# The first groups of an input projection are reordered: two groups of differential attention ahead of the small group, weight loads woven into the load of x

## The diff under test

The order of the groups was: small, then eight of differential attention. It becomes two groups of attention (PA0), the small one (PS), two of attention (PA1), and four in a loop (PA). x is loaded in eight parts instead of four, and each part is followed by one weight unit of the first group. On PE the transposes of x, all 32 of them ahead of the first multiplication before, are now done two parts ahead and then one part (four transposes) behind each of the first six units. The norm's weight is loaded and transposed alone; the convolution's rows are transposed behind the last attention group. The short operations on the small group's output are spread over the units of PA1.

```diff
-X_LOADS = 4
+X_LOADS = 8
+X_COLS = D_MODEL // X_LOADS
...
-EARLY_UNITS = {5: (0,), 7: (1, 2, 3)}
-PS = Part(0, 0, 1, FULL_UNITS, 1)
-PA = PS.next(4, 2 * FULL_UNITS, 2)
+PA0 = Part(0, 0, 1, 2 * FULL_UNITS, 2)
+PS = PA0.next(1, FULL_UNITS, 1)
+PA1 = PS.next(1, 2 * FULL_UNITS, 2)
+PA = PA1.next(2, 2 * FULL_UNITS, 2)
...
+        x_banks = [M[1], M[2], M[3], stream[1][0], stream[1][1], M[0], M[1], M[2]]
...
+            sp.dma_start(rows_g[:, :], pre_norm_g[0].rearrange("(b d) -> b d", d=P)).then_inc(g_landed, 16)
+            for u in range(FULL_UNITS):
+                load_x(u)
+                load_first(u)
+            sp.dma_start(rows[0:32, :], ml_conv_w[0].rearrange("j (b d) -> (j b) d", d=P)).then_inc(rows_landed, 16)
+            sp.dma_start(rows[32:40, :], ml_conv_b[0].rearrange("(b d) -> b d", d=P)).then_inc(rows_landed, 16)
+            load_group(FULL_UNITS, PA0, 0, FULL_UNITS, w_in_d, COL_A + GROUP)
...
+            for u in range(FULL_UNITS):
                 load_small(u)
+            for g in range(2):
+                load_group(FULL_UNITS, PA1, 0, g * FULL_UNITS, w_in_d, COL_A + (2 + g) * GROUP)
...
             for b in range(8):
                 act.wait_ge(x_turned, b + 1)
                 for k in range(2 * b, 2 * b + 2):
-                    nc.scalar.activation(xhi[:, k, :], banks[b][:, (k % 2) * SEQ:(k % 2 + 1) * SEQ], ACT.Copy,
+                    nc.scalar.activation(xhi[:, k, :], x_banks[b][:, (k % 2) * SEQ:(k % 2 + 1) * SEQ], ACT.Copy,
                                          scale=cols[:, 40 + k:41 + k]).then_inc(xhi_ready, 1)
-                for u in EARLY_UNITS.get(b, ()):
-                    round_unit(PS, 0, u - AHEAD)
+                round_unit(PA0, 0, b - AHEAD)
...
+            for u in range(FULL_UNITS - AHEAD, FULL_UNITS):
+                round_unit(PA0, 0, u)
+                if u in (5, 6):
+                    square_x(u - 5)
             act.wait_ge(msx_ready, 1)
             nc.scalar.activation(rstdx, rstdx, ACT.Sqrt).then_inc(stdx_ready, 1)
+            act.wait_ge(rstdx_ready, 2)
+            take_da(PA0, 0, 0, 0)
...
-            for b in range(8):
+            for b in range(2):
                 turn_x(b)
-
-            pe.wait_ge(xlo_ready, 4)
             for u in range(FULL_UNITS):
                 pe.wait_ge(xlo_ready, UNIT_KT * (u + 1))
-                multiply(PS, 0, u, u, FULL_UNITS, 0, xhi, xlo, SMALL)
+                multiply(PA0, 0, u, u, FULL_UNITS, 0, xhi, xlo)
+                if u + 2 < FULL_UNITS:
+                    turn_x(u + 2)
+            open_banks(PA0, 0, 1)
+            for u in range(FULL_UNITS):
+                multiply(PA0, 0, FULL_UNITS + u, u, FULL_UNITS, 1, xhi, xlo)
+            open_banks(PS, 0, 0)
+            for u in range(FULL_UNITS):
+                multiply(PS, 0, u, u, FULL_UNITS, PS.group0 % 2, xhi, xlo, SMALL)
+            for g in range(2):
+                open_banks(PA1, 0, g)
+                for u in range(FULL_UNITS):
+                    multiply(PA1, 0, g * FULL_UNITS + u, u, FULL_UNITS, (PA1.group0 + g) % 2, xhi, xlo)
...
+            pe.wait_ge(rows_landed, 2 * 16)
+            nc.tensor.transpose(M[3][:, 0:40], rows[:, :], ident[0:40, 0:40]).then_inc(conv_turned, 1)
             pe.wait_ge(kv_normed, 7)
```

More of the change, by code:

```diff
@@ L124, in landed_count, with unit_width @@
     use = (part.unit0 + k) // RING
-    if part is PS and use < 2:
-        return 48 * (use + 1)
-    return i * (16 * part.units // RING) + (16 * (use - 2) + 96 + 16)
+    small0, small1 = PS.unit0 // RING, PA1.unit0 // RING
+    small_uses = min(max(use + 1 - small0, 0), small1 - small0)
+    return i * (16 * part.units // RING) + (16 * (use + 1) + 32 * small_uses)
+def unit_width(part, k):
+    return SMALL if PS.unit0 <= part.unit0 + k < PA1.unit0 else GROUP
 class Steps:
@@ L177, in build @@
         selrow = sb("selrow", [ML_HEADS, ML_HEADS, P])
-        rows = sb("rows", [56, P])
+        rows = sb("rows", [40, P])
         cols = sb("cols", [P, 56])
@@ L365, in load_small @@
             def load_small(u):
-                slot = u % RING
-                if u >= RING:
-                    sp.wait_ge(wlo_ready, u - RING + 1)
+                slot = (PS.unit0 + u) % RING
+                sp.wait_ge(wlo_ready, PS.unit(0, u) - RING + 1)
                 for at, col, n in ((KV0, COL_DSA_KV, DSA_LATENT), (IK0, COL_IK, IDX_DIM + IDX_HEADS),
@@ L373, in load_small, with load_x, load_first @@
                                  ).then_inc(raw_landed[slot], 16)
-            for n in range(X_LOADS):
-                part_of_x = slice(n * D_MODEL // X_LOADS, (n + 1) * D_MODEL // X_LOADS)
+            def load_x(n):
+                part_of_x = slice(n * X_COLS, (n + 1) * X_COLS)
                 sp.dma_start(x_sb[:, :, part_of_x], x_d[:, :, part_of_x]).then_inc(x_landed[n], 16)
[L378 to L386, removed]
+            def load_first(u):
+                if u >= RING:
+                    sp.wait_ge(wlo_ready, u - RING + 1)
+                sp.dma_start(raw[:, u % RING, :, :],
+                             w_in_d[:, UNIT_KT * u:UNIT_KT * (u + 1), COL_A:COL_A + GROUP]
+                             ).then_inc(raw_landed[u % RING], 16)
+            sp.dma_start(rows_g[:, :], pre_norm_g[0].rearrange("(b d) -> b d", d=P)).then_inc(g_landed, 16)
[5 more added lines that the diff above has]
+            load_group(FULL_UNITS, PA0, 0, FULL_UNITS, w_in_d, COL_A + GROUP)
             for to, of in ((lam_in[:, :, :].rearrange("p a b -> p (a b)"), da_lambda[0].rearrange("a b -> (a b)")),
@@ L390, in _ @@
                 sp.dma_start(to, of.partition_broadcast(P)).then_inc(consts_landed, 16)
-            for u in range(RING, FULL_UNITS):
+            for u in range(FULL_UNITS):
                 load_small(u)
+            for g in range(2):
+                load_group(FULL_UNITS, PA1, 0, g * FULL_UNITS, w_in_d, COL_A + (2 + g) * GROUP)
             with sp.Fori(0, PA.turns) as i:
                 for g in range(2):
-                    load_group(FULL_UNITS, PA, i, g * FULL_UNITS, w_in_d, i * 2 * GROUP + (COL_A + g * GROUP))
+                    load_group(FULL_UNITS, PA, i, g * FULL_UNITS, w_in_d, i * 2 * GROUP + (COL_A + (4 + g) * GROUP))
             for turn0, col in ((0, COL_ML_QKV), (2, COL_ML_OZ)):
@@ L551, in round_unit @@
                 slot = (part.unit0 + n) % RING
-                width = SMALL if part is PS and n < FULL_UNITS else GROUP
+                width = unit_width(part, n)
                 act.wait_ge(raw_landed[slot], landed_count(part, i, n))
@@ L578, in square_x, with take_da @@
                                      accum_out=ssx[:, t:t + 1]).then_inc(ssx_ready, 1)
[L581 to L584, removed]
+            def take_da(part, i, g, of_turn):
+                take_group(part, i, (g + 1) * FULL_UNITS, (part.group0 + g) % 2,
+                           [area0[:, t, bass.ds(i * 2 * GROUP + (of_turn * 2 + g) * GROUP, GROUP)]
+                            for t in range(TILES)])
@@ new lines, in _ @@
+            take_da(PA0, 0, 0, 0)
+            for u in range(FULL_UNITS, 2 * FULL_UNITS):
+                round_unit(PA0, 0, u)
+            take_da(PA0, 0, 1, 0)
+            for u in range(FULL_UNITS):
+                round_unit(PS, 0, u)
+            take_group(PS, 0, FULL_UNITS, PS.group0 % 2, [small[:, t, :] for t in range(TILES)], SMALL)
+            for g in range(2):
+                for u in range(FULL_UNITS):
+                    round_unit(PA1, 0, g * FULL_UNITS + u)
+                    if g == 0 and u == 1:
+                        act.wait_ge(lam_sum_ready, 2)
+                        nc.scalar.activation(lam2, lam2, ACT.Exp).then_inc(lam_exp_ready, 1)
+                        act.wait_ge(row_ready, 1)
+                        nc.scalar.activation(forget_t, forget_t, ACT.Exp).then_inc(row_act, 1)
+                    if g == 0 and u == 2:
+                        act.wait_ge(row_act, 1)
+                        nc.scalar.activation(forget_t, forget_t, ACT.Ln, bias=one).then_inc(row_act, 1)
+                    if g == 0 and u == 3:
+                        act.wait_ge(kv_ms_ready, 1)
+                        nc.scalar.activation(rstdkv[:, 0:4], rstdkv[:, 0:4], ACT.Sqrt).then_inc(kv_std_ready, 1)
+                take_da(PA1, 0, g, 1)
@@ L606, in _ @@
                         round_unit(PA, i, g * FULL_UNITS + u)
-                    take_group(PA, i, (g + 1) * FULL_UNITS, (PA.group0 + g) % 2,
-                               [area0[:, t, bass.ds(i * 2 * GROUP + g * GROUP, GROUP)] for t in range(TILES)])
+                    take_da(PA, i, g, 2)
+            act.wait_ge(conv_turned, 1)
+            nc.scalar.activation(cols[:, 0:40], M[3][:, 0:40], ACT.Copy).then_inc(cols_ready, 1)
             act.wait_ge(prep_turned, 1)
@@ L840, in _ @@
                 for k in range(2 * b, 2 * b + 2):
-                    nc.vector.scalar_tensor_tensor(xlo[:, k, :], banks[b][:, (k % 2) * SEQ:(k % 2 + 1) * SEQ],
```

(88 more changed lines are left out.)

12 lines of the change are left out of this document (5 added, 7 removed).

## What the kernel has to compute

```python
h = rmsnorm(x, pre_norm_g)                       # x: 256 tokens x 2048, float32
proj = jnp.einsum('bsd,dn->bsn', h, w_in)        # w_in: 2048 x 18776
(da_q, da_k, da_v, da_z, ml_qk, ml_v, ml_if, ml_o, ml_z,
 dsa_q, dsa_kv, idx_q, idx_k, idx_w, dsa_z, gates) = split(proj)
y_a = diff_attention(da_q, da_k, da_v, ...) * silu(da_z)     # the first 4096 columns of w_in
y_b = mlstm(ml_qk, ml_v, ml_if, ml_o, ...) * silu(ml_z)
y_c = dsa_attention(dsa_q, dsa_kv, idx_q, idx_k, idx_w, ...) * silu(dsa_z)
mixed = sum(sigmoid(gates[n]) * (y_n @ w_branch[n]) for n in range(3))
out = x + rmsnorm(mixed @ w_out, post_norm_g)
```

## Baseline

| | |
|---|---|
| time, median of 3 runs | 1132.26 us (1131.77 to 1134.38) |
| the profiled execution | 1131.7 us, its span 1130.0 us, clock of PE 0.993 of full speed |
| busy: PE, DVE, ACT, POOL | 1102.7, 661.3, 542.3, 69.3 us |
| chain that ended last | PE 93%, DVE 3%, SP's queue 2%, ACT 1% |
| 0 to 10 us | PE busy 4.01 us, DMA 225 GB/s |
| 10 to 15 us | PE busy 3.67 us, DMA 286 GB/s |
| 15 to 30 us | PE busy 14.78 us |
| 30 to 55 us | PE busy 23.15 us |
| landing of a 512 KB load, median over the span | x 5.6 us, w_in 3.7 us after its issue |
| the same over the first 50 us | x 5.6 us, w_in 5.1 us |

### Profiler output for the unedited kernel

The page is one execution under the profiler, slowest core; times in us unless marked ns, Lnnn a source line. Parts: engine busy times, 40 slices in busy tenths (PEclk is TensorE's granted clock), DMA queues, the critical chain, the costliest instruction groups (busy, mean ns, idle before and its releaser), DMA issues.

```text
span 1130.0 us, 15511 instructions
## 1 busy us (share of the span) xinstructions
PE 1102.7 (98%) x5191; PEld 915.0 (81%) x5191; DVE 661.3 (59%) x922; ACT 542.3 (48%) x722; POOL 69.3 (6%) x114
## 2 busy tenths in 40 slices
PE   7999999999999999999899999999999999999995
PEld 6788888888888888889787778888888888888884
DVE  4744444666666576667766566666556644556554
ACT  6644444555454554544346444454444444445442
POOL 1000000100100011121210000000000000000001
PEclk9999999999999999999999999999999999999998
DMA  8666666656556546656566555655555476676552
GB/s 242 222 194 190 199 188 192 179 169 181 171 167 169 168 147 186 187 174 205 150 178 188 170 165 185 207 165 167 167 164 155 129 220 194 195 242 225 196 194 76
DMA packets 112406, 205.19 MB, mean 182 GB/s; under 512 B 11064, under 2 KB 15728, under 8 KB 111984
## 3 DMA queue, kind: packets, MB, share of 16 engines
q1 hardware_dynamic: 112368, 204.70, 60.0%
HBM read 202.57 MB, written 2.10 MB: 181 GB/s over the span
## 4 chain that ended last, share of the span: by engine, by line
PE 93%; DVE 3%; SPq 2%; ACT 1%; issue 1%; DMA 0%; DVEq 0%; ACTq 0%
PE stream L1256 29%; PE stream L1258 28%; PE stream L1257 28%; DVE wlo L821 1%; SPq L371 1%; PE stream L1385 1%; PE mixer L1527 1%; DVE area L1239 1%; PE stream L1386 0%; ACT whi L556 0%; PE mixer L1554 0%; PE mixer L1543 0%; PE mixer L1351 0%; PE mixer L1463 0%; PE mixer L1520 0%
## 5 line engine op out<-in xcount | busy, mean ns | idle before, releaser
L821 DVE TENSOR_TENSOR wlo<-raw,whi 128x1024 fp32r<-128x1024 f32 (+1 forms) x378 | 460.8, 1222 | 425.6 <-ACT whi L556 423.8
L556 ACT ACTIVATE whi<-raw 128x1024 fp32r<-128x1024 f32 (+1 forms) x378 | 397.6, 1054 | 558.8 <-PE stream L1258 520.4
L1256 PE MATMUL stream<-whi,xboth 128*128 128x512 f32 (+1 forms) x1248 | 493.7, 396 | 7.5 <-DVE area L986 4.0
L1258 PE MATMUL stream<-whi,xboth 128*128 128x512 f32 (+1 forms) x1248 | 485.3, 389 | 0.0
L1257 PE MATMUL stream<-wlo,xboth 128*128 128x512 f32 (+1 forms) x1248 | 484.8, 388 | 0.0
L1256 PEld LDWEIGHTS stream<-whi,xboth 128*128 128x128 f32 x1248 | 235.1, 188 | 59.4 <-issue 6.1
L1258 PEld LDWEIGHTS stream<-whi,xboth 128*128 128x128 f32 x1248 | 235.1, 188 | 49.3
L1257 PEld LDWEIGHTS stream<-wlo,xboth 128*128 128x128 f32 x1248 | 235.5, 189 | 45.8
L1256 PE MATMUL stream<-whi,yhi 128*128 128x512 f32 x192 | 76.7, 399 | 0.0
L1258 PE MATMUL stream<-whi,ylo 128*128 128x512 f32 x192 | 74.9, 390 | 0.0
L1257 PE MATMUL stream<-wlo,yhi 128*128 128x512 f32 x192 | 74.8, 389 | 0.0
(11 more groups left out here) (251 smaller groups left out, 608.8 us busy)
## 6 DMA issues: line engine op xcount, KB each, us to landing
raw<-in_w_in SPq DMA_DIRECT2D x288, 512.0 KB, 3.7
raw<-in_w_branch SPq DMA_DIRECT2D x48, 512.0 KB, 4.6
raw<-in_w_out SPq DMA_DIRECT2D x32, 512.0 KB, 3.9
mixed<-in_x SPq DMA_DIRECT2D x4, 512.0 KB, 5.6
raw<-in_w_in SPq DMA_DIRECT2D x8, 256.0 KB, 4.0
area<-in_x SPq DMA_DIRECT2D x2, 1024.0 KB, 8.9
out<-area SPq DMA_DIRECT2D x8, 256.0 KB, 2.3
raw<-in_dsa_w_uv SPq DMA_DIRECT2D x4, 256.0 KB, 2.9
```

What stands on the lines that cost most here:

```text
L556: nc.scalar.activation(whi[:, slot, :, 0:width], raw[:, slot, :, 0:width], ACT.Copy).then_inc(whi_ready, 1)
L821: nc.vector.tensor_tensor(wlo[:, slot, :, 0:width], raw[:, slot, :, 0:width], whi[:, slot, :, 0:width].bitcast(F32), ALU.subtract).then_in ...
L1256: nc.tensor.matmul(to, left_hi[:, kt, tokens], high, start=first, stop=False)
L1258: last = nc.tensor.matmul(to, left_lo[:, kt, tokens], high, start=False, stop=final)
```

## Expected

PE was taken as the bound. First group ending at 37.4 us, second 21.7, small group 15.1 and transpose 0.3 gave 74.5 against 75.7 us: 1.2 gained of 1132.3, so 1131.1 us, range 1128.2 to 1134.2.

## Measured

The kernel needs nearly the same time, 0.37% less.

| | before | after |
|---|---|---|
| time, median of 7 runs | 1132.26 us (1130.29 to 1134.38) | 1128.49 us (1127.43 to 1129.65) |
| ratio after / before | | 0.9963, 95% interval 0.9952 to 0.9973 |
| the profiled execution: time, span | 1131.7, 1130.0 us | 1127.43, 1125.7 us |
| clock of PE over the span | 0.993 | 0.995 |
| first multiplication of a weight unit | 14.60 us | 9.17 us |

The account below looks back on a forecast made before the run.

Parts of the forecast that it names:

- within 0.2%: Whole kernel: the time changes by no more than 0.2% either way, given a chance of 0.57.
- PE starts near 9.1 us instead of 14.6: Kernel start: first weight unit lands near 6.4 us, rounding and splitting take 1.05 and 1.22 us, then PE multiplies.
- Six parts of x are still to be turned, 0.95 us each: First group: transposing one x part adds 0.95 us, so a unit with a part costs PE 3.65 us.
- the first unit was priced at 2.7 us: First weight unit on PE: twelve matmuls at 0.226 us each, 2.7 us for the unit.
- the prediction's sum without the moved transpose: Start of third attention group: first group to 37.4 us, second 21.7, small group 15.1, leaving out the added transpose's 0.3.
- The chain behind it is as long: First group: x roundings, unit rounding, split and hand-overs make 3.7 us; small waits, about 1 us at the last unit.
- The twelve units and 32.5 us: Kernel before, after PE's last early wait at 43.16 us: twelve units need 32.5 us, ending two attention groups at 75.7.
- The short operations, spread over units, should cost PE nothing more: Short operations spread over units with 8 us of lead: no added PE time.
- The way to the slower side: First group's eviction, thirteenth unit, small group's loads: two 2 us PE waits give 1135 us; slower by over 0.2%: 0.16.
- the rest of the kernel as a constant, shifted: After the first two attention groups and the small one: only the 1.2 us gained there carries into the total.

## Review

### Why the prediction missed the size: transposes priced at the lower clock, and a fall of the clock left out

The prediction said 1131.1 us, a gain of 1.2 us, and "within 0.2%" as the likeliest. Measured were 1128.49 against 1132.26 us, ratio 0.9963 (0.9952 to 0.9973), and in a repeat 1128.50 against 1131.81. The time lies inside the range of 1128.2 to 1134.2 us; the gain is three times what was forecast.

**The main cause** of the measured gain is that PE no longer waits within and behind the small group: 2.1 us of waits before, 0.3 us after, in the profiled executions. A second part is that PE's clock was at the lower level for less time later in the kernel. A third, the earlier start itself, brought 1.2 us in one profiled execution and nothing in another. A transpose moved behind the attention groups takes 0.3 us back. For the clock the number is the mean of many executions: 0.9937 over 63 of the kernel before, 0.9948 over 17 of the changed one, and that difference times 1130 us is about 1.3 us; on one and the same chip it was 0.9941 and 0.9947, or 0.7 us. Both are upper estimates, since a stretch at the lower clock costs nothing where PE is idle. In the two profiled executions the clock's part was 1.7 us, one fall of 3.41 us at 405 us; where the clock fell in executions without a profile isn't known.

**The first 76 us in the profiled executions.** The third attention group began at 72.88 us instead of 75.93, 3.05 us earlier. The first multiplication started 5.4 us earlier (9.17 against 14.60 us). Most of that is given back: the transposes of six parts of x, now behind the units, hold up the multiplications by 0.36, 0.61, 0.39, 0.59, 0.42 and 0.58 us, 2.95 in all, and the first unit took 4.04 us instead of 2.7 because the clock was still low, 1.3 us more. That leaves about 1.2 us for the weave of loads, transposes and units. The rest is waits that are gone: 2.1 us in which PE stood within and behind the small group before, of which 1.39 us were for DVE, busy with the block of short operations; 0.3 us in the changed kernel. In a profiled execution of the repeat the clock rose later, the first unit took 5.2 us, and the third group began at 74.19 us: the weave brought nothing there, and the 1.8 us of waits were all the lead.

The runs bear this out. With the old start put back and the new order and the spread short operations kept, the kernel took 1129.88 us beside 1128.50 for the changed one and 1131.81 for the one before: 1.9 of 3.3 us remain without the weave, at a clock (0.9937) no higher than that of the kernel before (0.9941 beside it), and PE doesn't wait for DVE behind its first multiplication. The other 1.4 us are the weave and the clock together, and the clock (0.9937 against 0.9947) can be up to 1.1 us of them; the ratios' intervals (0.9978 to 0.9999 and 0.9962 to 0.9981) just touch. So the weave by itself isn't shown to bring anything clear of noise. With only the block of short operations put back together the kernel took 1130.89 us, ratio 0.9989: PE lost 0.8 us at the fifth unit behind the small group, and the clock up to 1.0 us more. So the spread of the short operations is worth some 0.8 us of PE's time by itself in the new order. That the other 1.0 us of waits went because a large group, and not the small one with its fast units, now meets the square root and the table load is argued from the traces and wasn't run alone.

**Point by point:**

- "PE starts near 9.1 us instead of 14.6" held: 9.17 us.
- "Six parts of x are still to be turned, 0.95 us each" is the step that failed. The 0.95 us were read from transposes at 10 us of the kernel before, where PE ran at its lower clock; there a transpose lasts 0.42 us and they start 0.21 us apart, so that four take up 0.85 us even there, since half the duration of the row of eight counts the tail of the last one. Behind the first unit the clock was up, the transposes start 0.11 us apart, and a part held PE up by 0.49 us on average: 2.95 us instead of 5.7.
- For the same reason the first unit was priced at 2.7 us, the pace of 80 to 150 us, though it would be the first dense work of PE. It took 4.0. The two errors go opposite ways and leave 1.4 us of gain unforecast. In the profiled execution of the repeat, where the unit took 5.2 us, they all but cancelled: the third group began at 74.19 us, where the prediction's sum without the moved transpose has 74.2. That agreement is luck.
- "The chain behind it is as long", 3.7 us with a wait of 1 us at the last unit, was too long: the unit's rounding starts 0.73 us after the first of the two roundings of x ahead of it, the hand-overs included, and the only wait was 0.26 us.
- The twelve units and 32.5 us that end the first groups of the kernel before at 75.7 us were right: 75.93. The changed kernel was put at 74.5 us; it came at 72.9, or 73.2 with the moved transpose.
- "The short operations, spread over units, should cost PE nothing more" held: PE has no wait between 34 and 100 us.
- The way to the slower side, the square root and the small group's three-part loads making PE wait 2 us each, did not happen.
- The prediction took the rest of the kernel as a constant, shifted. It wasn't: in the profiled pair 1.7 us came from the clock 330 us later, and over all executions the recorded clock differs by 0.7 to 1.3 us. That a shift can do this was tested: seven extra multiplications (1.6 us of PE's time) in the changed kernel cost about 3 us, with the clock under 0.995 in ten of ten executions; fifteen (3.4 us) cost about the same, with 0.995 in eight of ten.

The Trainium skill, "TensorE: Matmul & The Clock Gate", section "What's actually happening", says that the lower clock is TensorE's default and that activity lifts it. By that rule the trace agrees: multiplications started 0.43 us apart until 11.8 us and 0.23 us apart after it, and with PE kept busy on transposes of the identity from 1.6 us on, the fast pace held from the first unit at 8.57 us.

The same page and section say that the point of transition varies from run to run. The trace agrees here too: in two executions of the changed kernel the rise came near 11.8 and near 14.4 us, and the third attention group began at 72.88 and 74.19 us.

**Left open:** which moment, counted from what, decides whether the clock falls. Seven and fifteen extra multiplications in the changed kernel show that a shift of the later work matters. The time since the program's start alone isn't what counts: the clock fell behind four-row matmuls that began at 402.66 us, and didn't behind ones that began at 402.79 us in another kernel. Seven extra multiplications in the kernel before (1132.22 us, ratio 1.0008, 0.9998 to 1.0017) didn't decide whether that kernel can be shifted out of its fall, since they filled its waits: the third attention group began at 75.64 us, no later than the 75.93 us without them.

### What to carry to other kernels

Before a duration is carried from one place of a kernel to another, look at the clock there by the distance of two starts of one shape, not by the busy share: here transposes started 0.21 us apart at the start of the kernel and 0.11 us apart ten microseconds later. When the start of a kernel is reordered, count what the earlier start gives back and look first at the waits round the short, serial operations: 5.4 us of earlier start brought 1.2 us in one execution and nothing in another, and the waits that went brought about 1.8 in both. When a gain or loss of a microsecond or two shows up far behind the edit, compare the record of the clock, over many executions and not in one profile, before looking for another cause.

### What the runs showed of the hardware

- The clock fell without PE being idle. Ahead of the fall at 405.3 us in the kernel before, PE was busy in every slice, but with transposes and with matmuls of four rows of the array. The fall lasted 3.41 us and cost 1.7. Both kernels do that work, and the clock fell there in three of ten profiled executions. A true idle stretch of 4.0 us near 541 us had a fall in it or just behind it in each of the profiled executions, of 3.4 us in eight and of 6.8 us in two, the run with the short operations together and the repeat of the changed kernel.
- Ahead of the first rise the granted clock of a window reads 1.00 (0 to 10 us in both kernels) while the starts are 0.43 us apart, the pace of the stretch that reads 0.50. The reading counts only from the first recorded change; the lower clock at a kernel's start must be read from the pace.
- The rise at the start came near 11.8 and 14.4 us in two executions of the same kernel. With all transposes of x ahead of the first multiplication it came near 12.8 us in the kernel before and near 19.0 us in the run with the old start put back, whose first unit so lost 2.4 us, more than half of the whole measured gain.
